# The first tile of five sweeps in token halves, and their square sums on TensorE alone

## The diff under test

Two edits at the five norms of `TILE_FIRST`.

First, tile 0 in token halves. `post_first_dve` takes the reciprocal of tokens 0 to 127 alone, makes that half of `xgt(0)`, signals, and then does the same with tokens 128 to 255. Tile 1 gets the same short cut as tile 0 (its product of mix and gain lies in `H[:, 0, :]`), so two more products are made ahead of the wait. The updates of x for tiles 0 and 1 are done together as pair 0 in the common loop, behind `xgt(1)`. On TensorE step kc = 0 becomes 8 matmuls of 128 columns in place of 4 of 256 (`sweep_half_pe`), the first four of which need only the first half. `XG_BASE` counts 6 signals a norm in place of 5.

Second, at these norms GpSimd adds no squares. TensorE sums all eight tiles of squares, 8 matmuls, waiting on `sq_pair`. They stand between the two pairs of step kc = 5, no longer behind step kc = 4. `b2_0_in` now goes the same way as the other four.

```
-            _at += 5 if name in TILE_FIRST else 4
+            _at += 6 if name in TILE_FIRST else 4
...
-        SWEPT_DIRECT = ("ff_in0", "b1_1_in", "xa_in1", "ff_in1")
+        SWEPT_DIRECT = TILE_FIRST
...
         def sums_pool(eng, own, name, base=SQ):
 
+            if name in SWEPT_DIRECT:
+                return
...
+            if norm in SWEPT_DIRECT:
+                for t in range(DC):
+                    if t % 2 == 0:
+                        pe.wait_ge(sem["sq_pair"], SQ_AT[norm] + t // 2 + 1)
+                    mm = nc.tensor.matmul(STAT, ones, A[:, SQ + t, :], start=(t == 0), stop=(t == 7))
+            else:
+                pe.wait_ge(sem["sq_sum"], SUMS[norm] + 1)
+                mm = nc.tensor.matmul(STAT, ones, A[:, SQ, :], start=True, stop=True)
...
+                if kc == 0 and norm in TILE_FIRST:
+                    for h in range(2):
+                        pe.wait_ge(sem["xg_ready"], XG_BASE[norm] + h + 1)
+                        sweep_half_pe(pe, pairs, h)
+                    continue
                 pe.wait_ge(sem["xg_ready"], xg_step(norm, kc))
-                sweep_step_pe(pe, pairs, xgt, kc)
-                if kc == stats_after:
+                late = norm in SWEPT_DIRECT and kc == stats_after + 1
+                sweep_step_pe(pe, pairs[:1] if late else pairs, xgt, kc)
+                if late or norm not in SWEPT_DIRECT and kc == stats_after:
                     pre_stats_pe(pe, norm, second)
+                if late:
+                    sweep_step_pe(pe, pairs[1:], xgt, kc)
...
+        def prepare_first_dve(dve, own, gain):
+
+            for t, moved in ((0, VAR), (1, H[:, 0, :])):
+                own(nc.vector.tensor_scalar(xgt(t), xt(t), gain(t), None, ALU.mult))
+                own(nc.vector.tensor_scalar(moved, mix(t), gain(t), None, ALU.mult))
+
+        def post_first_dve(dve, own):
+
+            for h in range(2):
+                cols = slice(h * P, h * P + P)
+                own(nc.vector.reciprocal(R[:, cols], STD[:, cols]))
+                own.wait()
+                own(nc.vector.tensor_tensor(VAR[:, cols], VAR[:, cols], R[:, cols], ALU.mult))
+                own.wait()
+                nc.vector.tensor_tensor(XG[:, 0, cols], XG[:, 0, cols], VAR[:, cols], ALU.add).then_inc(sem["xg_ready"], 1)
+            own(nc.vector.tensor_tensor(H[:, 0, :], H[:, 0, :], R[:, :], ALU.mult))
+            own.wait()
+            nc.vector.tensor_tensor(xgt(1), xgt(1), H[:, 0, :], ALU.add).then_inc(sem["xg_ready"], 1)
...
-            for p in range(1 if norm in TILE_FIRST else 0, 4):
+            for p in range(4):
...
-                gain_dve(dve, norm, p, gain)
+                if p or norm not in TILE_FIRST:
+                    gain_dve(dve, norm, p, gain)
```

More of the change, by code:

```diff
@@ L327, in program @@
             XG_BASE[name] = _at
-            _at += 5 if name in TILE_FIRST else 4
+            _at += 6 if name in TILE_FIRST else 4
         def xg_step(norm, kc):
-            return XG_BASE[norm] + (kc // 2 + 1 if norm not in TILE_FIRST else kc + 1 if kc < 2 else kc // 2 + 2)
+            return XG_BASE[norm] + (kc // 2 + 1 if norm not in TILE_FIRST else kc + 2 if kc < 2 else kc // 2 + 3)
         SQ_AT, _at = {}, 0
@@ L337, in program @@
             _at += {"gate": 8, "b3_in": 12}.get(name, 4)
-        DIRECT = ("xa_out1",)
+        DIRECT = ("xa_out1",) + TILE_FIRST
         SUMS = {}
@@ L376, in sweep_pe, with sweep_half_pe @@
             for kc in range(8):
+                if kc == 0 and norm in TILE_FIRST:
[3 more added lines that the diff above has]
+                    continue
                 pe.wait_ge(sem["xg_ready"], xg_step(norm, kc))
-                sweep_step_pe(pe, pairs, xgt, kc)
-                if kc == stats_after:
+                late = norm in SWEPT_DIRECT and kc == stats_after + 1
+                sweep_step_pe(pe, pairs[:1] if late else pairs, xgt, kc)
+                if late or norm not in SWEPT_DIRECT and kc == stats_after:
                     pre_stats_pe(pe, norm, second)
+                if late:
+                    sweep_step_pe(pe, pairs[1:], xgt, kc)
+        def sweep_half_pe(pe, pairs, h):
+            for name, p in pairs:
+                b, u = bank_of(name, p), unit_of(name, p, 0)
+                if h == 0:
+                    pe.wait_ge(arrived[u % SLOTS], 16 * (u // SLOTS + 1))
+                    if TURN_AT[name, p]:
+                        pe.wait_ge(evac[b], TURN_AT[name, p])
+                for m in range(2):
+                    at = m * T + h * P
+                    nc.tensor.matmul(PB[b][:, at:at + P], W[:, u % SLOTS, 0, m * P:m * P + P], XG[:, 0, h * P:h * P + P],
+                                     start=(h == 0 and m == 0), stop=False, skip_group_check=True)
         def squares_act(act, norm, ready):
@@ L1177, in post_gain_dve @@
                 ins.then_inc(evac[b], 1)
-        def post_tile_dve(dve, own, t, step):
-            own(nc.vector.tensor_tensor(mix(t), mix(t), R[:, :], ALU.mult))
-            own.wait()
[L1183 to L1197, removed]
+        def prepare_first_dve(dve, own, gain):
[11 more added lines that the diff above has]
+            own(nc.vector.tensor_tensor(H[:, 0, :], H[:, 0, :], R[:, :], ALU.mult))
+            own.wait()
+            nc.vector.tensor_tensor(xgt(1), xgt(1), H[:, 0, :], ALU.add).then_inc(sem["xg_ready"], 1)
         def post_dve(dve, own, name, lin, norm, gain, factor=None):
@@ L1202, in post_dve @@
                 wait_evac(dve, lin, 0)
-                own(nc.vector.tensor_scalar(xgt(0), xt(0), gain(0), None, ALU.mult))
-                own(nc.vector.tensor_scalar(VAR, mix(0), gain(0), None, ALU.mult))
+                prepare_first_dve(dve, own, gain)
             dve.wait_ge(sem["pre_std"], PRE[name] + 1)
-            own(nc.vector.reciprocal(R[:, :], STD[:, :]))
-            own.wait()
+            if norm in TILE_FIRST:
+                post_first_dve(dve, own)
+            else:
+                own(nc.vector.reciprocal(R[:, :], STD[:, :]))
+                own.wait()
             if factor is not None:
@@ L1210, in post_dve @@
                 own.wait()
-            if norm in TILE_FIRST:
-                post_first_dve(dve, own, name, lin, norm, gain)
-            for p in range(1 if norm in TILE_FIRST else 0, 4):
+            for p in range(4):
                 wait_evac(dve, lin, p)
```

## The program it belongs to

```
x = x + rmsnorm(mix, g_post)        # mix: output of the block before
h = rmsnorm(x, g_pre)               # input of the next block
u = h @ w
rmsnorm(v, g) = v * rsqrt(mean(v*v) + 1e-6) * g
```

## Baseline

| | before |
|---|---|
| median of 3 runs | 3111.47 us |
| profiled execution, its own time | 3109.91 us |
| profiled execution, span | 3108.0 us |
| TensorE busy | 98% of the span |
| VectorE, ScalarE, GpSimd busy | 43%, 22%, 9% |
| mean granted TensorE clock | 0.998 |

### Its profile

How to read it: one execution, slowest core, us unless ns; L and a number is a source line. 1 busy time by engine, 2 the same in 40 slices (tenths; PEclk the granted TensorE clock), 3 DMA queues, 4 the chain that set the end, 5 groups by cost and what they waited for, 6 DMA issues and landing times.

```text
span 3108.0 us, 42692 instructions
## 1 busy us (share of the span) xinstructions
PE 3043.2 (98%) x17534; PEld 2303.8 (74%) x17534; DVE 1328.8 (43%) x2831; ACT 671.5 (22%) x1238; POOL 293.4 (9%) x253
## 2 busy tenths in 40 slices
PE   9999999999999999999999999999999999999998
PEld 8788899988899888998899988889443434333333
DVE  4622389464389545754457544445211111111101
ACT  3621121252221143101211133420111000100101
POOL 1220001170011100001100013200000000000000
PEclk9999999999999999999999999999999999999999
DMA  7544344434244433444344443236999999999997
GB/s 260 150 149 143 122 174 166 161 125 148 97 177 170 161 122 124 174 164 148 109 171 176 150 163 122 82 127 271 395 426 426 426 427 426 427 425 428 425 427 329
DMA packets 79045, 722.14 MB, mean 232 GB/s; under 512 B 8928, under 2 KB 8928, under 8 KB 12560
## 3 DMA queue, kind: packets, MB, share of 16 engines
q1 hardware_dynamic: 76864, 712.08, 58.2%
q0 software_dynamic: 1856, 7.38, 1.1%
q10 hardware_dynamic: 144, 0.05, 0.0%
HBM read 718.39 MB, written 1.08 MB: 231 GB/s over the span
## 4 chain that ended last, share of the span: by engine, by line
PE 83%; DMA 7%; DVE 4%; SPq 3%; POOL 1%; ACT 1%; issue 1%; POOLq 0%; ACTq 0%; DVEq 0%
PE bank L292 28%; PE bank L2463 11%; PE bank L1476 11%; PE bank L3806 9%; PE bank L312 7%; PE bank L3788 5%; DMA arena<-in_experts 3%; PE bank L3772 3%; DMA tables<-in_experts 3%; SPq L4055 2%; SPq L4053 1%; DMA weight_ring<-in_experts 1%; PE bank L3761 1%; PE bank L2760 1%; POOL arena L353 0%
## 5 line engine op out<-in xcount | busy, mean ns | idle before, releaser
L292 PE MATMUL bank<-normed_residual,weight_ring 128*128 128x256 f32 x2400 | 533.6, 380 | 0.0
L292 PEld LDWEIGHTS bank<-normed_residual,weight_ring 128*128 128x128 f32 x2400 | 451.4, 190 | 65.8 <-issue 7.1
L3992 DVE TENSOR_TENSOR arena<-bank,arena 128x512 f32<-128x512 f32 x32 | 22.2, 692 | 625.4 <-PE bank L3806 625.4
L292 PE MATMUL bank<-arena,weight_ring 128*128 128x256 f32 x1144 | 252.5, 379 | 1.2 <-DVE arena L3184 0.8
L292 PEld LDWEIGHTS bank<-arena,weight_ring 128*128 128x128 f32 x1144 | 216.4, 190 | 30.9 <-DVE arena L3184 1.2
L3806 PE MATMUL bank<-arena 128*64 128x512 f32 x944 | 211.9, 593 | 9.4 <-DMA arena<-in_experts 9.4
L312 PE MATMUL bank<-gained_residual,weight_ring 128*128 128x256 f32 x896 | 202.8, 385 | 9.8 <-DVE gained_residual L403 6.7
L312 PEld LDWEIGHTS bank<-gained_residual,weight_ring 128*128 128x128 f32 x896 | 171.9, 193 | 37.0 <-DVE gained_residual L403 8.7
L353 POOL TENSOR_TENSOR arena<-arena 128x512 f32<-128x512 f32 x47 | 68.6, 1460 | 1162.5 <-ACT arena L389 745.8
L3806 PEld LDWEIGHTS bank<-arena 128*64 128x64 f32 x944 | 67.1, 137 | 146.5 <-issue 128.2
L3806 PE MATMUL bank<-weight_ring,arena 128*64 128x512 f32 x720 | 160.9, 594 | 9.7 <-DMA weight_ring<-in_experts 9.7
(11 more groups left out here) (500 smaller groups left out, 4703.1 us busy)
## 6 DMA issues: line engine op xcount, KB each, us to landing
weight_ring<-in_stream SPq DMA_DIRECT2D x291, 1024.0 KB, 4.8
arena<-in_experts SPq DMA_DIRECT2D x88, 2048.0 KB, 38.6
weight_ring<-in_experts SPq DMA_DIRECT2D x68, 2048.0 KB, 38.8
normed_residual<-in_experts SPq DMA_DIRECT2D x18, 1024.0 KB, 35.4
tables<-in_experts SPq DMA_DIRECT2D x18, 1024.0 KB, 37.3
gained_residual<-in_experts SPq DMA_DIRECT2D x17, 1024.0 KB, 40.3
residual<-in_experts SPq DMA_DIRECT2D x17, 1024.0 KB, 43.1
arena<-rows POOLq DMA_DIRECT2D x8, 512.0 KB, 6.8
```

Source lines behind the costliest of these rows:

```text
L292: mm = nc.tensor.matmul(PB[b][:, m * T:m * T + T], l, r, start=(kc == 0), stop=(kc == chunks - 1))
```

## Forecast, written ahead of the run

TensorE, busy 98% of the span, bounds the kernel. Four windows at +2.15 us each (8.6 in all) and b2_0_in at -0.75 sum to +7.85, on the median 3111.47 giving 3119.3 us; range 3114.8 to 3122.5.

## Measured

The kernel needs nearly the same time, 0.29% more.

| | before | after |
|---|---|---|
| median | 3111.34 us (8 runs, 3109.91 to 3113.14) | 3120.16 us (8 runs, 3119.47 to 3120.34) |
| profiled execution: time, span | 3109.91, 3108.0 us | 3120.18, 3118.4 us |
| GpSimd busy | 9% of the span | 9% |

The ratio is 1.0029, with a 95% interval of 1.0020 to 1.0039: 8.8 us slower. The middle of the interval lies above the 0.2% that were set as the bound of no change, and its lower end lies on that bound.

What follows compares the result with a forecast made beforehand.

Steps and rivals of the forecast that it cites:

- the place of pair 0: VectorE, each norm: pair 0's update between tile 1 and pair 1 makes step 2 0.71 us later.
- The gap ahead of step 2: TensorE, each norm: it waits until 7.40 us after zero, from 5.87 at ff_in1 and b2_0_in, 6.40 at the others.
- The rate of the matmuls of 128 columns: TensorE's step 0 in halves: 0.12 us a record, 8 records 0.96 us; the extra cost is hidden in the wait.
- +1.44 at four norms: Edit 2's part of each 19.05 us window's +2.15: GpSimd's wait -0.60, -0.11, five more matmuls at 0.43 us.
- the forecast sum (7.85): All five windows: 8.6 us added at four norms, 0.75 taken off at b2_0_in, +7.85 us.
- Predicted -0.75: b2_0_in's window falls from 21.95 to 21.20 us: 7 matmuls added, GpSimd's wait and the slow records gone.
- H was said to come in time: Sweep end: H's halves come at 20.6 and 21.8, wanted at 21.20 and 22.9; 0.6 us to spare.
- Third tile in time: Rival at step 2: pair 1 comes no later than now, each norm saves 0.71 us, 3115.8 us; chance 0.18.
- The tail takes it up: Rival in the experts' phase: DMA stream starts independently, so all 7.85 us vanish, 3111.5 us; chance 0.06.
- The clock falls: Rival at ff_in1 and b2_0_in: gaps slow TensorE, up to 1.7 us each, 3122.7 or 3121.0 us; chance 0.09.
- several short gaps add up to one long one: TensorE's first steps at ff_in1 and b2_0_in: gaps of 0.6, 0.6 and 1.5 us may together lower the clock.

Runs made afterwards that it cites:

- The halves alone: Changed kernel with edit 2 undone (GpSimd adds squares, statistics behind step 4, as before): 3114.03 us, ratio 1.0011 to the kernel before.
- pair 1 first: Changed kernel with pair 1 made ahead of pair 0's update on VectorE (order 1, 0, 2, 3): 3113.17 us, ratio 1.0007 to the kernel before.
- late statistics: Kernel before with b2_0_in in the direct form and 3 statistics matmuls moved inside step 5 at all five norms: 3105.45 us, ratio 0.9984.
- the fifth norm alone: Kernel before with only b2_0_in joining the four direct norms (3 statistics matmuls behind step 4 in place of 1): 3108.25 us, ratio 0.9991.
- late statistics and pair 1 first: The late statistics kernel with tile 0's two update instructions moved behind pair 1: 3104.87 us, ratio 0.9983 to the kernel before.
- the sums alone: Kernel before with edit 2 alone: TensorE sums all eight tiles of squares inside step 5, tile 0 whole: 3116.51 us, ratio 1.0018.
- the halves with GpSimd adding: The pair 1 first kernel, but GpSimd adds pairs 0 to 2 again, with 3 statistics matmuls inside step 5: 3108.45 us, ratio 0.9992 to before.

## Looking back

### Why the prediction was right

The forecast was 3119.3 us and 3120.16 was measured. The two mechanisms, the sizes of their terms and the places of the gaps came out as forecast, but for the two points told under edit 2.

**Edit 1, the halves.** Predicted 0.71 at each norm, by the place of pair 0. The halves alone cost 0.71 to 0.74 in the four windows, step 2 is at 7.40, and moving pair 0 behind pair 1 takes the lateness away. The reciprocal of 128 columns, which no row of before had, takes 0.95. The gap ahead of step 2 is the one predicted. The rate of the matmuls of 128 columns was taken a little high (0.12 us a record; 16 take 1.78, 0.11 each); it lies in front of the gap and changed nothing.

**Edit 2, the sums.** Predicted +1.44 at four norms with edit 1's part taken off, measured 1.55. The term that was mis-sized is steps 2 to 5: 28 records at the rate are 6.04, and they take 6.15 in every window where a wait stands ahead of them; where none does they keep the rate (36 records in 7.78 with pair 1 first). Before, the same 0.1 us was hidden in TensorE's wait for GpSimd. Five times 0.12 (the 0.11 with rounding) makes the 0.6 us between the forecast sum (7.85) and the inner stretch (8.47).

The prediction's sum took off 0.60 at each of the four norms for the wait for GpSimd, and did not ask what this needs. The late statistics show that the place inside step 5 is enough for it: with GpSimd's sums kept, the window is 18.44, and with all eight matmuls in the same place it is 20.60. (All eight behind step 4, where the statistics stood before, was not run.) The difference, 2.16, is five matmuls at their full rate. At these four norms edit 2 was a gain of 0.61 by the place and a loss of 2.16 by the matmuls.

**b2_0_in.** Predicted -0.75, measured -0.63, the same 0.12 off. The slow records went with the gap (clock 1.00), and the fifth norm alone gave the 2.9 us that gap and slow spell are worth.

**What is behind.** H was said to come in time with 0.6 us to spare. In no window of the changed kernel does TensorE wait for it. It is the next limit all the same: with late statistics and pair 1 first, the deviation at ff_in0 is there before VectorE's weight sums end, and H's lateness costs 0.25.

**The rivals.** Third tile in time: fell, by step 2 at 7.40. The tail takes it up: fell, by the landmarks, 9.48 late at the router and 10.08 late in the experts. The clock falls: it did not at either norm; the granted clock is 1.00 in all five windows, with the three gaps of ff_in1 and b2_0_in among them.

The Trainium skill, "TensorE: Matmul & The Clock Gate", Part 1, has the clock fall after idling and return with sustained work. The windows of b2_0_in agree: with the long gap ahead of the statistics the mean granted clock is 0.92 (before) and 0.93 (edit 1 alone), and without it 1.00 (all the other kernels). That several short gaps add up to one long one, as the prediction thought possible by that rule, did not show in these traces. The spell at the kernel's start, told below, has no long gap ahead of it.

### What to carry to other kernels

An earlier start of an engine is worth only what its next wait leaves of it: follow the chain to the first point at which the two engines meet again (here the third tile), and order the feeding engine's work by when it is wanted, with the updates of state that nobody waits for at the end. Moving sums from an idle engine to the one that is busy for 98% of the span pays up to the length of the wait that it removes, with the slow records behind it, and no further: 2 matmuls at b2_0_in gained 2.9 us, 5 more at each of the four other norms lost 1.55 (2.16 less the 0.6 that their place gained). A wait for a slow helper is cheaper to cover by placing half a step of ready work ahead of it (0.6 us at each norm, no instruction added).

### What the runs showed of the hardware

Behind a gap TensorE's next records took 0.1 us more than their rate: 28 records 6.15 us behind a wait, 6.04 by the rate of 0.216, in all 15 windows of the changed kernel, of the sums alone and of the late statistics.

The lower clock came in spells even without a long gap. At the kernel's start, with a pause of 0.43 us and 16 narrow matmuls (32 records of 32 columns) ahead, the same 64 records took 13.90 us in five of the nine profiled executions and 15.58 (41.56 - 25.98) in the four others: the changed kernel, each edit alone, and the halves with GpSimd adding. The mean granted clock of the stretch shown above is 1.00 against 0.91. What decides between the two is not shown. The zeros of the first window lie between 372.89 and 374.27 us in the nine, the four with the spell last. So the start makes 1.4 us of difference among them; where the rest of the 3.2 us between the eight runs of the kernel before comes from is not shown.

GpSimd's additions held VectorE up for most of the time that the two ran side by side: at b1_1_in, with the halves and GpSimd adding, two sums of 128x512 took 1.80 and 1.64 us beside additions of 1.27 and 1.63, about 1.0 us more than the 0.69 that all these sums took in the kernel with pair 1 first, where GpSimd adds nothing.
